# RMS norms of a two-block transformer: token sums gathered per partition, and three more norms summed inside the dense stages

## What was changed

`Norm.pe_add` takes each 128 squares x 128 tokens as weights and moves one column of ones, so the sums arrive with tokens on partitions, one PSUM column for 128 tokens. Root and reciprocal then act on 128 partitions and 4 or 6 columns, and the spread uses the inverse column, broadcast, as weights and the identity as the moving operand. The post norms after the MLA output projection and after its MLP are now summed inside those dense stages, whose PSUM ring falls from 4 to 3 slots at 768 tokens. The sums of the `ada` MLPs' post norms also move into the dense tiles, and the last copy of the `ada_w` rows goes behind the squares.

```diff
     def act_root(self, act):
         act.wait_ge(self.summed, self.kt * (self.it + 1))
-        act.activation(self.k.root[:, 0:self.tok], self.sums[0:1, :], ACT.Sqrt,
-                       bias=self.k.c["eps"][0:1, 0:1]).then_inc(self.root, 1)
+        act.activation(self.k.nst[:, 0:self.nt], self.stat, ACT.Sqrt, bias=self.k.c["eps"]).then_inc(self.root, 1)
...
     def pe_add(self, pe, t):
         k = self.k
         pe.wait_ge(self.squared, t + 1 + self.kt * self.it)
-        for c0, w in chunks(self.tok):
-            last = pe.matmul(self.sums[:, c0:c0 + w], k.c["ones"], k.sqt[:, t % 2, c0:c0 + w],
-                             start=t == 0, stop=t == self.kt - 1)
+        for j in range(self.nt):
+            last = pe.matmul(self.stat[:, j:j + 1], k.sqt[:, t % 2, j * P:(j + 1) * P], k.c["ones"][:, 0:1],
+                             start=t == 0 and j == 0, stop=True, skip_group_check=True)
         last.then_inc(self.summed, 1)
...
     def pe_spread(self, pe):
-        pe.wait_ge(self.root, 1 + self.it)
+        k = self.k
+        pe.wait_ge(self.inverse, 1 + self.it)
         for j in range(self.nt):
-            last = pe.matmul(self.stat[:, j:j + 1], self.k.root[:, j * P:(j + 1) * P], self.k.c["ones"][0:1, 0:1],
-                             start=True, stop=True)
-        last.then_inc(self.column, 1)
-        for j in range(self.nt):
-            pe.wait_ge(self.diag, j + 1 + self.nt * self.it)
-            last = pe.matmul(self.rb[:, j * P:(j + 1) * P], self.k.c["ones"], self.k.diag[:, j * P:(j + 1) * P],
+            last = pe.matmul(self.rb[:, j * P:(j + 1) * P], k.inv[:, j:j + 1].to_broadcast([P, P]), k.c["ident"],
                              start=True, stop=True)
         last.then_inc(self.spread, 1)
 
     def dve_all(self, dve):
         k = self.k
-        dve.wait_ge(self.column, 1 + self.it)
-        dve.reciprocal(k.nst[:, 0:self.nt], self.stat).then_inc(self.inverse, 1)
-        dve.wait_ge(self.inverse, 1 + self.it)
-        for j in range(self.nt):
-            dve.tensor_scalar(k.diag[:, j * P:(j + 1) * P], k.c["ident"], k.nst[:, j:j + 1], None,
-                              ALU.mult).then_inc(self.diag, 1)
+        dve.wait_ge(self.root, 1 + self.it)
+        dve.reciprocal(k.inv[:, 0:self.nt], k.nst[:, 0:self.nt]).then_inc(self.inverse, 1)
         dve.wait_ge(self.spread, 1 + self.it)
...
-    ring = 4
+    ring = 4 if tok == SEQ else 3
...
-                    if last_group and y_norm and not ada and j >= T1 + 2:
+                    if last_group and y_norm and j >= T1 + 2:
                         y_norm.pe_add(pe, j - T1 - 2)
                 if last_group and y_norm:
-                    for t in range(0 if ada else KT - 2, KT):
+                    for t in range(KT - 2, KT):
                         y_norm.pe_add(pe, t)
...
-        n = stage_project(nc, k, "mla_o", stream, n, k.hhi, k.hlo, y, TOK, UNITS_2)
+        n = stage_project(nc, k, "mla_o", stream, n, k.hhi, k.hlo, y, TOK, UNITS_2, mla_norm)
...
+        n = stage_mlp(nc, k, "mlp0", stream, n, y, hid_hi, hid_lo, TOK, parts_of(b, 0, 1, TOK), parts_of(b, 0, 2, TOK, 3), UNITS_2,
+                      mlp_norm, mla_norm)
+        stage_residual(nc, k, "mlp0r", y, TOK, parts_of(b, 0, 3, TOK), mlp_norm)
```

More of the change, by code:

```diff
@@ L202 @@
 class Norm:
-    NAMES = ("squared", "summed", "root", "column", "inverse", "diag", "spread")
+    NAMES = ("squared", "summed", "root", "inverse", "spread")
     def __init__(self, k, name, src, kt, tok, bank, it=0, sems=None):
@@ L217, in __init__ @@
         self.sems = sems or [k.sem(f"{name}_{s}") for s in self.NAMES]
-        self.squared, self.summed, self.root, self.column, self.inverse, self.diag, self.spread = self.sems
-        self.sums = self.rb = k.ps[:, bank * 512:bank * 512 + tok]
-        self.stat = k.ps[:, 3584:3584 + self.nt]
+        self.squared, self.summed, self.root, self.inverse, self.spread = self.sems
+        self.rb = k.ps[:, bank * 512:bank * 512 + tok]
+        self.stat = k.ps[:, bank * 512:bank * 512 + self.nt]
     def at(self, it):
@@ L1273, in group @@
                         unit_ready(pe, k, n, it, 4)
-                    if j < T1:
+                    old = j - ring
+                    if old < 0:
                         if not first:
-                            pe.wait_ge(s["added"], T2 * it - (T1 - 1 - j))
-                    elif j < 2 * T1:
-                        pe.wait_ge(s["relu"], T1 * it + (j - T1) + 1)
+                            pe.wait_ge(s["added"], T2 * it + old + 1)
+                    elif old < T1:
+                        pe.wait_ge(s["relu"], T1 * it + old + 1)
                     else:
-                        pe.wait_ge(s["added"], T2 * it + j - 2 * T1 + 1)
+                        pe.wait_ge(s["added"], T2 * it + old - T1 + 1)
                     _, outs = tile_out(k, j % ring, tok)
@@ L1355, in group, with take_rows @@
                     split_hi(act, k, n0 + 5, (s["ready"], (T1 + T2) * it + 12), it=it, per=4)
[L1356 to L1359, removed]
+                if ada and not last_group:
+                    take_rows(it)
+            def take_rows(it):
+                act.wait_ge(m["summed"], it + 1)
+                act.activation(k.mod[:, bass.ds((FF_GROUPS * ada.layer + it) * 2 * ADA_C, 2 * ADA_C)],
+                               k.ps[:, 3584:3584 + 2 * ADA_C], ACT.Copy).then_inc(m["out"], 1)
             with act.Fori(0, FF_GROUPS - 1) as it:
@@ L1368, in _ @@
                     y_norm.act_square(act, t)
+            if ada:
+                take_rows(FF_GROUPS - 1)
         @block.vector
@@ L2333, in second_block @@
     rings(k, "second", 175)
+    mla_norm = Norm(k, "mla_norm", y, KT, TOK, 6)
     stage_modulation(nc, k, b, a, stream)
@@ L2343, in second_block @@
         rings(k, "rest", 175)
-        n = stage_project(nc, k, "mla_o", stream, n, k.hhi, k.hlo, y, TOK, UNITS_2)
+        n = stage_project(nc, k, "mla_o", stream, n, k.hhi, k.hlo, y, TOK, UNITS_2, mla_norm)
     with k.sem_scope():
-        n = stage_mlp(nc, k, "mlp0", stream, n, y, hid_hi, hid_lo, TOK, parts_of(b, 0, 1, TOK), parts_of(b, 0, 2, TOK, 3), UNITS_2)
-        stage_residual(nc, k, "mlp0r", y, TOK, parts_of(b, 0, 3, TOK))
+        mlp_norm = Norm(k, "mlp0_norm", y, KT, TOK, 6)
+        n = stage_mlp(nc, k, "mlp0", stream, n, y, hid_hi, hid_lo, TOK, parts_of(b, 0, 1, TOK), parts_of(b, 0, 2, TOK, 3), UNITS_2,
+                      mlp_norm, mla_norm)
+        stage_residual(nc, k, "mlp0r", y, TOK, parts_of(b, 0, 3, TOK), mlp_norm)
     c = Bag()
@@ L2545, in build @@
         k.sqt, k.acc, k.diag = at("sq", [P, 2, TOK], F32, 47), at("acc", [P, TOK], F32, 53), at("diag", [P, TOK], F32, 56)
-        k.nst, k.root = at("norm_stat", [P, 8], F32, 59), k.acc[0:1, :]
+        k.nst, k.inv = at("norm_root", [P, 8], F32, 59), at("norm_inverse", [P, 8], F32, 59.03125)
         k.tiny = at("tiny", [P, 1], F32, 207.75)
```

## The program it belongs to

```python
def rms_norm(x, g):
    xf = x.astype(jnp.float32)
    y = xf * lax.rsqrt(jnp.mean(xf * xf, axis=-1, keepdims=True) + RMS_EPS)
    return (y * g.astype(jnp.float32)).astype(x.dtype)
...
    x = x + rms_norm(mixed, norm_g[1])
    hf = rms_norm(x, norm_g[2])
    ff = jnp.square(jax.nn.relu(hf @ w_ff1)) @ w_ff2
    return x + rms_norm(ff, norm_g[3])
```

## The kernel as it stood

| | before |
|---|---|
| median time | 3916.3 us |
| the profiled execution: its time, its span | 3916.41 us, 3914.6 us |
| TensorE busy | 3526.4 us (90%) |
| VectorE busy | 1918.2 us (49%) |
| ScalarE busy | 1355.6 us (35%) |
| GpSimd busy | 570.7 us (15%) |
| mean granted TensorE clock | 0.933 of full speed |

### One profiled run, no edit

One profiled execution on the slowest core, in us unless ns is written; L12 is line 12 of the kernel. 1 busy time (PEld: TensorE's weight loads), 2 busy tenths in 40 slices (PEclk: granted clock), 3 DMA queues, 4 the chain that ended last, 5 costly groups with the idle time before them and its releaser, 6 DMA issues. The chain is left out here.

```text
span 3914.6 us, 45596 instructions
## 1 busy us (share of the span) xinstructions
PE 3526.4 (90%) x17364; PEld 2858.6 (73%) x17364; DVE 1918.2 (49%) x2408; ACT 1355.6 (35%) x1980; POOL 570.7 (15%) x389
## 2 busy tenths in 40 slices
PE   7887989999788798999967998899999688889998
PEld 5665868887566586888755887788888477767886
DVE  4373337776327333777634651533332444455443
ACT  3265234443326523433323442322122333333222
POOL 0141004333014100433300110100000100010000
PEclk9888989999898899999978999999999899989999
DMA  3101224442210123344210001111111011102221
GB/s 130 67 1 54 97 97 148 152 150 75 87 67 1 43 97 108 134 157 158 78 48 17 18 12 74 44 55 64 64 64 43 33 44 43 43 32 81 96 92 64
DMA packets 58341, 287.09 MB, mean 73 GB/s; under 512 B 9825, under 2 KB 11105, under 8 KB 30945
## 3 DMA queue, kind: packets, MB, share of 16 engines
q1 hardware_dynamic: 58208, 285.34, 20.5%
HBM read 283.21 MB, written 2.10 MB: 73 GB/s over the span
## 5 line engine op out<-in xcount | busy, mean ns | idle before, releaser
L163 PE MATMUL ps<-h_hi,w_hi_rest 128*128 128x512 f32 (+1 forms) x1072 | 390.3, 364 | 38.7 <-DVE w_lo_rest L152 22.5
L1246 POOL TENSOR_TENSOR ada_context<-ada_context,ada_scaled 128x768 f32<-128x768 f32 x112 | 305.8, 2730 | 465.9 <-ACT ada_scaled L1327 461.8
L152 DVE TENSOR_TENSOR w_lo_mix<-w_raw,w_hi_mix 128x2048 fp32r<-128x2048 f32 x96 | 244.7, 2550 | 259.0 <-ACT w_hi_mix L146 258.9
L164 PE MATMUL ps<-h_lo,w_hi_rest 128*128 128x512 f32 (+1 forms) x1072 | 369.8, 360 | 0.0
L163 PE MATMUL ps<-h_hi,w_hi_mix 128*128 128x512 f32 x768 | 313.7, 408 | 17.3 <-DVE w_lo_mix L152 12.7
L166 PE MATMUL ps<-h_hi,w_lo_rest 128*128 128x512 f32 (+1 forms) x1072 | 327.2, 360 | 0.0
L166 PE MATMUL ps<-h_hi,w_lo_mix 128*128 128x512 f32 x768 | 312.0, 406 | 0.0
L164 PE MATMUL ps<-h_lo,w_hi_mix 128*128 128x512 f32 x768 | 311.1, 405 | 0.0
L350 POOL TENSOR_TENSOR x<-x,y 128x512 f32<-128x512 f32 (+1 forms) x32 | 63.8, 1994 | 1604.7 <-DVE y L356 1604.7
L255 PE MATMUL ps<-sq,consts 128*128 128x512 f32 (+1 forms) x372 | 183.3, 643 | 122.8 <-ACT sq L230 122.8
L146 ACT ACTIVATE w_hi_rest<-w_raw 128x2048 fp32r<-128x2048 f32 x82 | 156.3, 1908 | 359.9 <-PE ps L166 357.0
(11 more groups left out here) (385 smaller groups left out, 7808.5 us busy)
## 6 DMA issues: line engine op xcount, KB each, us to landing
w_raw<-in_stream SPq DMA_DIRECT2D x205, 1024.0 KB, 4.8
ada_raw<-in_ada_w SPq DMA_DIRECT2D x128, 384.0 KB, 5.1
cmp_w<-in_cmp_w SPq DMA_DIRECT2D x8, 1024.0 KB, 7.4
mla_raw<-in_stream SPq DMA_DIRECT2D x8, 512.0 KB, 3.6
x<-in_x SPq DMA_DIRECT2D x1, 2048.0 KB, 9.1
out<-x SPq DMA_DIRECT2D x1, 2048.0 KB, 7.3
x<-in_ctx SPq DMA_DIRECT2D x1, 1024.0 KB, 11.3
consts<-in_consts SPq DMA_DIRECT2D x1, 832.0 KB, 11.8
```

Source lines behind the costliest of these rows:

```text
L152: dve.tensor_tensor(k.wlo[:, n % 2, 0:width], k.raw[:, n % 2, 0:width], k.whi[:, n % 2, 0:width].bitcast(F32), ALU.subtract).then_inc(k.w_ ...
L163: pe.matmul(out, whi, xhi, start=start, stop=False)
L164: pe.matmul(out, whi, xlo, start=False, stop=False)
L1246: pool.tensor_tensor(ada.context, ada.context, ada.scaled[:, j % 2, :], ALU.add).then_inc(m["context"], 1)
```

## A guess before measuring

It took TensorE as busy for 90% of the span, with nothing overlapping inside a norm. Savings of 53 - 10 + 7 = 50 us, less a little for a falling clock, gave 3870 us, range 3842 to 3906.

## Measured

Run time stayed within half a per cent, up by 0.5%.

The changed kernel takes 3936.7 us (median of five runs, 3932.54 to 3938.44) against 3916.3 us before: ratio 1.005, 95% interval 1.0037 to 1.0063. It is slower by half a per cent. The profiled execution took 3938.44 us.

What follows compares the result with a forecast made beforehand.

Steps and rivals of the forecast that it cites:

- the price of a sum: In the new norms: a one-column pass 0.13 us, a 768-token sum 1.5 us; about 140 sums give back some 10 us.
- The tails: Root to first use in norms: 2.2 us saved at 512 tokens (15 tails), 2.9 at 768 (7), 53 us.
- The moves: Dense-stage post-norm sums: 2 us gained after MLA projection, 2 after its MLP, 1 to 2 per `ada` MLP; 7 us.
- The rival: Standalone norms: one-column matmuls halve TensorE's clock, some 77 sums cost about 1 us more each, 3940 us; chance 0.11.

## Looking back

### Why the prediction was wrong

I forecast 3870 us, faster by 1.2%, with 0.11 for slower; the kernel took 3936.7 us against 3916.3, slower by 0.5%.

**Main cause.** The new sums load squares as weights and move a single column of ones, and in the norms that stand alone the granted TensorE clock is then at half (0.50, the 1.2 GHz level) through sums and tail. In eight of these eleven norms it was at half already when the first sum began, as in the kernel before; there the old sums brought it back to 1.00 within 3 to 6 us, and the new ones never did. In two it stood at 1.00 and fell within the new sums; in the first norm the trace has no clock record that early, but its passes come as far apart as at half. One operand shows it: with 128 columns of ones moving instead of one, in the standalone norms alone, with the same weights and as many passes, the clock came back and the kernel took 3878.87 us, 57.8 us less than the changed kernel and 0.94% under the kernel before (ratio 0.9906, 0.989 to 0.9923). A pass took as long with 128 columns as with one at the same clock, 0.21 us at half and 0.11 at full.

**The step that failed: the price of a sum.** I took a one-column pass at 0.13 us from the transposition of the old tail, 1.5 us for a 768-token sum, and some 10 us given back in all. At full clock the figure held, even a little high: inside the MLA projection a sum lengthened a tile by 1.32 us, from 8.43 to 9.75. But 77 sums, more than half of all, stand alone, and there a pass took 0.215 us and a 768-token sum 2.56. From the first sum's start to the root's start, read in the traces and added over the eleven standalone norms that both kernels have, it is 107.0 us before, 155.4 after, and 108.2 with 128 columns moving. So 48.4 us were lost there alone, where I had written 10 for all sums. The rows of the transposition told only what a pass costs in a run of 8 between other work, not what 96 of them in a row do to the clock.

**The tails were mis-sized, in part by the clock.** I expected 53 us from 22 shorter tails. From the root's start to the first use of the inverse the 22 tails sum to 96.8 us before and 65.0 after, so 31.8 us came. With 128 columns moving they sum to 56.6 us, so the clock of the standalone norms explains 8.4 of the 21 us that are missing: at half clock the spread of a 768-token norm took 2.93 us instead of 1.60. The rest was mis-sized in the first place. I took as the base the last norm's tail, 4.50 us, whose own spread ran at half clock; where the clock is full in both, as in the pre norm of the second layer's MLP, the tail fell from 3.57 to 1.73 us (the latter with 128 columns moving), 1.8 us saved where I wrote 2.2. And the four GLA heads, counted at 2.2 us each, gave 1.0 us together (14.2 to 13.2): the reciprocal there waits behind other work of VectorE, and the spread took 2.07 us at half clock where it took 1.16 before.

**The sum.** 48.4 lost less 31.8 gained is 16.6 of the 22.1 us by which the span grew (3914.6 to 3936.7). The other 5.5 us are the balance of the moves and of what the traces show beside them; I did not split them further. With 128 columns moving, the eleven norms' sums give back 47.2 us and the tails 8.4, which is 55.6 of the 60.0 us between the profiled spans (3936.7 and 3876.7).

**The moves: right for MLA, wrong for the `ada` MLPs.** They are four norms in all, those after the MLA projection, after its MLP and after the two `ada` MLPs. After the MLA projection I expected 7 us from the last eviction to the root, and 7.4 were measured instead of 17.7. For the `ada` MLPs I expected 1 to 2 us gained each. In-order TensorE waits there 6.0 us at the first sum for a square that ScalarE makes only after its scaled rows, which GpSimd paces, and the next tile runs at half clock. With these two moves undone the kernel took 3930.7 us, so by the medians they cost some 6 us together, which is not clear of the noise. The moves alone, with the old norm, changed nothing that can be measured: 3917.83 against 3917.26 us (0.9992 to 1.0011). The new form alone, with every sum in its old place, took 3949.73 us (1.0071 to 1.0105): in the new form the moves win 13 us back, since sums in a dense stage run at full clock.

**The rival named the cause; its number was partly luck.** The prediction's strongest way to slower was the clock at half in the standalone norms, about one microsecond more for each of some 77 sums, slow starts of the dense stages behind, and 3940 us; 3936.7 were measured. It got 0.11, and only a little was taken off the forecast. But the 77 sums cost 0.63 us more each (48.4 / 77), the tails gave 31.8 us instead of 53, and behind the MLP's pre norm of the MLA layer the dense stage started no slower (granted clock 0.69 over 12.7 us, 0.68 before): the errors cancelled. The profile had a warning: a mean clock of 0.933 is half clock for (1 - 0.933) x 2 = 13% of the span before, so the clock was not safe to assume; the old sums of the pre norm behind the MLA projection themselves began at 0.50 and rose to 1.00 after some 3 us, and the new ones stayed at 0.50.

The Trainium skill, "TensorE: Matmul & The Clock Gate", section "LDWEIGHTS (loading the stationary operand)", prices a load by its columns alone; for 128 columns that makes an estimate of 128 / 1.2 = 107 ns. The trace agrees at full clock (0.11 us a pass), and not at half, where a pass took 0.215; the measurement decides.

### What to carry to other kernels

Before matmuls with many moving columns are turned into loads with one moving column, look at where they stand: amid dense work they cost what a pass costs at full clock, standing alone they can leave the clock at half, or let it fall there, for themselves and for the tail behind them. Read the granted clock of the stretch, not the busy share, and try the wider moving operand, which here made no pass longer. A sum moved into a dense stage must also have its input ready when in-order TensorE reaches it; ask which queue its producer stands in.

### What the runs showed of the hardware that was not expected

- A full matmul row is no sign of a full clock: 20.29 us busy in a stretch of 21.20 us, 96 passes of one column, at a granted clock of 0.50 throughout.
- More moving columns made the same sums faster, by the clock alone: 96 passes of 128 columns took 13.38 us, waits for the squares included, where 96 of one column took 20.64. A pass took 0.21 us at half clock and 0.11 at full with either.
- A wait of 6.0 us in a dense stage was followed by 7.1 us at a granted clock of 0.50 (960.40 to 967.50 of the changed kernel), at nearly double the distance between dense matmuls (0.43 instead of 0.23 us), before it came back.
